# Four plain up-projection steps and eighteen seven-product steps in each feed-forward, in place of six and sixteen

### Which function is being tuned?

```
x = x + 0.5 * rmsnorm(swiglu(rmsnorm(x, f1_pre), f1_in, f1_out), f1_post)
...  # mixing layer
x = x + 0.5 * rmsnorm(swiglu(rmsnorm(x, f2_pre), f2_in, f2_out), f2_post)

def swiglu(h, w_in, w_out):
    gu = h @ w_in                  # (544, 1024) @ (1024, 5632)
    g, u = jnp.split(gu, 2, axis=-1)
    return (jax.nn.silu(g) * u) @ w_out   # (544, 2816) @ (2816, 1024)
```

### What was edited?

`PLAIN` goes from 6 to 4. Steps 4 and 5 of the first group of each feed-forward become mixed steps, ahead of `down0`; `plain_end` now stands around step 3. On ACT and DVE it now holds the front of the first mixed step in place of the splits for step 5 and for `down0`, and block 6 moves on DVE behind the second `mix_low`.

```diff
-PLAIN = GROUPS[0]
+PLAIN = 4
...
             def ffn(name, b, first):
-                product(f"{name}_down0", KD, 1, PLAIN, H, h_tiles(first))
+                up_mixed(f"{name}_up0", GROUPS[0], PLAIN)
+                product(f"{name}_down0", KD, 1, GROUPS[0], H, h_tiles(first))
                 for n in range(1, ENDS + 1):
-                    up_mixed(f"{name}_up{n}", GROUPS[n], n == 1)
+                    up_mixed(f"{name}_up{n}", GROUPS[n])
...
             def plain_end(name):
-                f, up0, down0, st = int(name == "f2"), f"{name}_up0", f"{name}_down0", Step(PLAIN - 1)
-                split(st, up0, ticket(st, up0)[0])
+                f, up0, st = int(name == "f2"), f"{name}_up0", Step(PLAIN - 1)
+                act.wait_ge(sig["psum_full"], ticket(st, up0)[0])
+                mix_front(up0, Step(PLAIN))
                 for n in range(3, 6):
                     act.wait_ge(sig["a_gone"], 3 * f + n - 2)
                     block_high(f, n)
-                split(Step(0), down0, ticket(Step(0), down0)[0])
+                mix_begin(up0, Step(PLAIN))
                 up_gate(up0, st)
                 up_high(up0, st)
                 block_high(f, 6)
-                act.wait_ge(sig["t_lo"], 7 * f + 4)
-                down_first(Step(0), *ticket(Step(0), down0))
...
-                mix_high(name, Step(0), 1)
-                steps(act, 0, n - 1, body)
+                mix_high(name, Step(first), 1)
+                steps(act, first, n - 1, body)
                 body(Step(n - 1), last=True)
...
             split(st, "f1_up0", ticket(st, "f1_up0")[0])
             up("f1_up0")(Step(1), *ticket(Step(1), "f1_up0"))
             block_high(0, 1)
-            split(Step(3), "f1_up0", ticket(Step(3), "f1_up0")[0])
             up("f1_up0")(st, *ticket(st, "f1_up0"))
             block_high(0, 2)
-            up("f1_up0")(Step(3), *ticket(Step(3), "f1_up0"))
-            stage("f1_up0", PLAIN, up("f1_up0"), first=4, end=PLAIN - 1)
             plain_end("f1")
...
-                mix_low(name, Step(0), 1)
-                steps(dve, 0, n - 1, body)
+                mix_low(name, Step(first), 1)
+                if first:
+                    block_low(int(name[:2] == "f2"), 6)
+                steps(dve, first, n - 1, body)
                 body(Step(n - 1), last=True)
...
                 t, quad, use = ticket(st, up0)
-                split(st, up0)
+                mix_front(up0, Step(PLAIN))
                 block_low(f, 3)
                 block_low(f, 4)
                 out_of(up0, j, st, t, quad, use)
+                mix_low(up0, Step(PLAIN), 0)
                 product_of(up0, st, quad, use)
-                split(Step(0), f"{name}_down0")
+                block_low(f, 5)
                 up_low(up0, st)
-                block_low(f, 5)
-                block_low(f, 6)
...
             block_difference(1, 0)
-            split_edge("f2_up0", 4)
             st = Step(2)
...
             block_sum(1, 0)
             block_sum(1, 1)
-            up("f2_up0", 4)(Step(3), *ticket(Step(3), "f2_up0"))
-            stage("f2_up0", PLAIN, up("f2_up0", 4), first=4, end=PLAIN - 1)
             block_low(1, 2)
```

More of the change, by code:

```diff
@@ L778, in plain_end, with up_mixed @@
                 dense(quad, placed(f"{name}_up0", st), 2, KD, A, gone=sig["a_gone"]).then_inc(sig["psum_full"], 1)
-            def up_mixed(name, n, begin):
+            def up_mixed(name, n, first=0):
                 f = name[:2]
@@ L813, in body @@
                     part(7, 6, 0, False, True).then_inc(sig["psum_full"], 1)
-                if begin:
-                    body(Step(0), 7 * (f == "f2"))
-                steps(pe, int(begin), n, body)
+                if first:
+                    body(Step(first), 7 * (f == "f2"))
+                    first += 1
+                steps(pe, first, n, body)
             def ffn(name, b, first):
-                product(f"{name}_down0", KD, 1, PLAIN, H, h_tiles(first))
+                up_mixed(f"{name}_up0", GROUPS[0], PLAIN)
+                product(f"{name}_down0", KD, 1, GROUPS[0], H, h_tiles(first))
                 for n in range(1, ENDS + 1):
-                    up_mixed(f"{name}_up{n}", GROUPS[n], n == 1)
+                    up_mixed(f"{name}_up{n}", GROUPS[n])
                     last = dict(loop=4, end=KD - 1 if b else KD - 2) if n == ENDS else {}
@@ L1467, in plain_end, with up_mixed @@
                 block_high(f, 6)
-                act.wait_ge(sig["t_lo"], 7 * f + 4)
-                down_first(Step(0), *ticket(Step(0), down0))
-            def up_mixed(name, n):
+            def up_mixed(name, n, first=0):
                 def body(st, last=False):
@@ L1498, in down_first @@
                 act.wait_ge(sig["sq_used"], 8)
+                if isinstance(st.i, int) and st.c == 0:
+                    act.wait_ge(sig["t_lo"], 7 * (use >= T0["f2_up0"] // 2) + 7)
                 fn(y[:, bass.ds(st.n, 1)].rearrange("p k a t -> p (k a) t"), banks(quad, 0, 2),
@@ L1514, in ffn @@
                 j = 2 * b + 1
-                stage(f"{name}_down0", KD, down_first, first=1, follow=f"{name}_up1")
+                up_mixed(f"{name}_up0", GROUPS[0], PLAIN)
+                stage(f"{name}_down0", KD, down_first, follow=f"{name}_up1")
                 for n in range(1, ENDS):
@@ L1802, in _ @@
             block_high(1, 2)
-            up("f2_up0")(Step(3), *ticket(Step(3), "f2_up0"))
-            stage("f2_up0", PLAIN, up("f2_up0"), first=4, end=PLAIN - 1)
             plain_end("f2")
@@ L2138, in ffn @@
             def ffn(name, b, after):
-                stage(f"{name}_down0", KD, lambda st, t, quad, use: None, first=1, follow=f"{name}_up1")
+                up_mixed(f"{name}_up0", GROUPS[0], PLAIN)
+                stage(f"{name}_down0", KD, lambda st, t, quad, use: None, follow=f"{name}_up1")
                 for n in range(1, ENDS):
@@ L2207, in _ @@
             up_low("f1_up0", st)
-            split(Step(3), "f1_up0")
             block_sum(0, 1)
-            up("f1_up0", 0)(Step(3), *ticket(Step(3), "f1_up0"))
-            stage("f1_up0", PLAIN, up("f1_up0", 0), first=4, end=PLAIN - 1)
             block_low(0, 2)
```

1 line of the change is left out of this document (removed).

### What did one profiled run look like?

How to read it: one execution, slowest core, us unless ns; L and a number is a source line. 1 busy time by engine, 2 the same in 40 slices (tenths; PEclk the granted TensorE clock), 3 DMA queues, 4 the chain that set the end, 5 groups by cost and what they waited for, 6 DMA issues and landing times.

```text
span 1183.2 us, 23057 instructions
## 1 busy us (share of the span) xinstructions
PE 1164.3 (98%) x9230; PEld 1123.5 (95%) x9230; DVE 778.9 (66%) x1075; ACT 548.2 (46%) x758; POOL 103.9 (9%) x138
## 2 busy tenths in 40 slices
PE   7999999999999999999999999999999999999997
PEld 6999999999999999999877699999999999999996
DVE  6853887368854965655378746873788358864666
ACT  6433555235543532212377745533555225553555
POOL 1500000000002012122050010000000000002102
PEclk9999999999999999999998999999999999999999
DMA  6213331242124032213056251113422233215202
GB/s 220 86 32 130 111 106 54 89 141 93 69 71 163 2 107 73 72 57 112 1 161 216 72 167 48 37 44 93 143 96 71 89 125 107 89 54 171 80 1 76
DMA packets 45404, 110.27 MB, mean 93 GB/s; under 512 B 5458, under 2 KB 11618, under 8 KB 45202
## 3 DMA queue, kind: packets, MB, share of 16 engines
q1 hardware_dynamic: 43522, 103.13, 26.0%
q0 software_dynamic: 1232, 5.01, 1.3%
q10 hardware_dynamic: 576, 1.08, 0.2%
HBM read 103.57 MB, written 5.64 MB: 92 GB/s over the span
## 4 chain that ended last, share of the span: by engine, by line
PE 93%; DVE 3%; ACT 2%; issue 1%; DMA 1%; ACTq 0%; DVEq 0%
PE PS L584 42%; PE PS L795 29%; PE PS L597 11%; PE PS L1087 2%; PE PS L911 1%; PE PS L765 1%; PE PS L618 1%; PE PS L938 1%; PE PS L1012 1%; DMA raw<-in_f_in 1%; PE PS L968 0%; ACT w_hi L1294 0%; PE PS L971 0%; PE PS L1118 0%; PE PS L1141 0%
## 5 line engine op out<-in xcount | busy, mean ns | idle before, releaser
L1294 ACT ACTIVATE w_hi<-raw 128x1024 fp32r<-128x1024 f32 (+2 forms) x77 | 93.2, 1211 | 159.0 <-PE PS L584 130.1
L1868 DVE TENSOR_TENSOR w_lo<-raw,w_hi 128x1024 fp32r<-128x1024 f32 (+2 forms) x76 | 108.9, 1433 | 81.4 <-ACT w_hi L1294 81.2
L795 PE MATMUL PS<-a_lo,w_hi 128*128 128x272 f32 x512 | 148.8, 291 | 0.0
L795 PE MATMUL PS<-a_hi,w_lo 128*128 128x272 f32 x512 | 147.7, 288 | 0.0
L584 PE MATMUL PS<-a_hi,w_hi 128*128 128x272 f32 x656 | 139.4, 294 | 8.4 <-DVE w_lo L2169 7.2
L795 PE MATMUL PS<-a_hi,w_hi 128*128 128x272 f32 x512 | 147.5, 288 | 0.0
L584 PE MATMUL PS<-a_lo,w_hi 128*128 128x272 f32 x656 | 136.9, 290 | 0.0
L584 PE MATMUL PS<-a_hi,w_lo 128*128 128x272 f32 x656 | 136.6, 290 | 0.0
L584 PE MATMUL PS<-h_hi,w_hi 128*128 128x272 f32 x576 | 119.6, 289 | 0.2
L584 PE MATMUL PS<-h_hi,w_lo 128*128 128x272 f32 x576 | 119.3, 289 | 0.0
L584 PE MATMUL PS<-h_lo,w_hi 128*128 128x272 f32 x576 | 118.9, 288 | 0.0
(11 more groups left out here) (471 smaller groups left out, 2621.5 us busy)
## 6 DMA issues: line engine op xcount, KB each, us to landing
raw<-in_f_in SPq DMA_DIRECT2D x86, 512.0 KB, 4.0
raw<-in_f_out SPq DMA_DIRECT2D x64, 256.0 KB, 2.7
raw<-in_w_rest SPq DMA_DIRECT2D x40, 256.0 KB, 2.9
raw<-in_f_out SPq DMA_DIRECT2D x32, 192.0 KB, 2.4
raw<-in_w_out SPq DMA_DIRECT2D x8, 512.0 KB, 4.6
raw<-in_ple_w_gate SPq DMA_DIRECT2D x8, 512.0 KB, 4.2
...
```

Source lines behind the costliest of these rows:

```text
L795: last = mm(PS[:, 4 * quad + bank, 0:HALF], w_[:, k * P:(k + 1) * P], a_[:, k, :], start=(start and k == 0 and i == 0), stop=(stop and k = ...
L1294: fn(pair[0][:, 0:width], raw[:, slot, 0:width], ACT.Copy).then_inc(sig["split_hi"], 1)
L1868: v.tensor_tensor(pair[1][:, 0:width], raw[:, slot, 0:width], pair[0][:, 0:width].bitcast(F32), ALU.subtract).then_inc(sig["split_lo"], 1)
```

### How long did it take before?

| | us |
|---|---|
| median of 3 runs | 1184.9 (1184.73 to 1186.62) |
| the profiled execution, its time | 1185.64 |
| its span, first to last instruction | 1183.2 |
| PE busy in it | 1164.3 (98%) |
| DVE busy | 778.9 (66%) |
| ACT busy | 548.2 (46%) |

### What happened to the run time?

Run time went up by 0.84%.

The changed kernel takes 1195.82 us (median of 4 runs, 1194.88 to 1197.66), the kernel before on the same chip 1184.82 (4 runs, 1183.59 to 1186.62). The ratio is 1.0084, with a 95% interval of 1.0071 to 1.0097: **0.84% slower**, 11.0 us. The prediction was 1195.9. The profiled execution of the changed kernel took 1194.88 us, with a span of 1192.5.

The account below looks back on a forecast made before the run. PE bounds the kernel (busy 1164.3 of 1183.2 us), but moved steps wait for DVE and ACT. Net of PE's saving, 2.6 + 8.4 = +11.0 us on 1184.9 gives 1195.9 us; range for 8 in 10: 1190.5 to 1200.5.

Parts of the forecast that it names:

- PE's saving, 4 x 1.46: Two steps in each feed-forward go from 96 to 84 matmuls, 12.05 to 10.59 us each: 5.8 us less PE work.
- First feed-forward, +2.6: Steps 4 and 5 there: 5.55 us of PE waits less 2 x 1.46 saved, so 2.6 us slower.
- Second feed-forward, +8.4: Steps 4 and 5 there, where DVE is already late: 11.25 us of waits less 2.9, so 8.4 us slower.
- The long wait: Ahead of step 4 in the second feed-forward, PE waits 6.95 us for DVE's front, which ends at 783.05.
- the snapshot's wait: At step 4's fifth product in the second feed-forward, PE waits 2.1 us for ACT's first snapshot.
- The clock fall: The 6.95 us wait surely brings half clock, up to 3.2 us lost; taken as 0, absorbed by later waits.
- a sign of being wrong: PE's products behind the 7 us wait being slow for longer than the waits behind them last.
- the fall in the mixing layer: After PE's 2.1 us wait, clock at 0.50 from 642.0 to about 648.4: 6.4 us, up to 3.2 us lost.
- the front is the only cost: Rival: ACT's row is shorter or step 5's front overlaps; +2.4 to +5.5 us, 1187.3 to 1190.4; chance 0.11.
- the waits are covered: Rival: DVE's fronts end by 59.65 and 776.15, the gain comes whole; -5.8 us, 1179.1; chance 0.04.
- the clock isn't absorbed: Rival: half rate through much of steps 4 and 5 in both feed-forwards; +3 to +6 us more, 1199 to 1202; chance 0.17.
- the fall at each of four waits: By the Trainium skill's rule, nothing absorbed, up to 3.2 us more at each of four waits over a microsecond.

Follow-up runs that it names:

- e5: Changed kernel with one weight sum repeated four more times on DVE ahead of step 4's front, in each feed-forward: 1202.41 us, ratio 1.0134 to the kernel before.
- e11: Changed kernel with DVE's low parts of blocks 3 to 6 made for only 136 of 1088 columns: 1191.80 us, ratio 1.0048 to the kernel before.
- e3: Changed kernel with step 4's front moved on DVE and ACT ahead of the last block sums, in both feed-forwards: 1194.76 us, ratio 1.0081 to the kernel before.
- e4: Changed kernel with step 4's first snapshot on ACT moved right behind step 3's silu, ahead of `h_hi` and block 6: 1196.56 us, ratio 1.0083 to before.

### Why was the prediction right, step by step?

**PE's saving, 4 x 1.46.** Right: 48 matmuls fewer, and step 5, which runs without a wait, took 10.70 us from 75.92 to 86.62, 0.1 us more than one in a steady row.

**First feed-forward, +2.6.** The waits were to be 1.25, 0.3, 2.2, 0.5 and 1.3; measured were 1.18, none, 1.79, 0.16 and 1.19. The listed waits are 1.2 us shorter in all, and still step 5 ended where it was put: 26.61 us after the end of step 3 against 24.08, +2.5. The rest is in step 4: 75.92 - 61.19 less its waits of 1.79, 0.16 and 1.19 is 11.6 us, not 10.6. Around each hand-over PE loses some tenths that the list doesn't name as idle: a matmul lasts 0.29 us in the records and the next begins 0.125 behind it, so the first 0.16 us or so of a stop aren't in the list, by an estimate from these two figures up to 0.7 us for the four stops from the fourth product to step 5. I had them inside the waits. The clock stood at 1.00 throughout, as the sum took it. The end was right because both were reckoned from DVE's and ScalarE's rows, not from PE's.

**Second feed-forward, +8.4.** The long wait is 6.98 us, against 6.95. From the end of step 3 to `down0` 32.41 us against 24.08: +8.3. The mis-sized term is the snapshot's wait, 2.1 forecast and 0.27 measured, and it shows how the clock's cost was absorbed. Windows of 1 us of the changed kernel: stretch, us, busy by engine (instructions), clock, DMA share, GB/s.

```profile
781.00:782.00 1.00, 0.00 (x0) 0.00 (x0) 0.97 (x3) 1.00 (x3) 0.00 (x0) 0.74 0.00 0
782.00:783.00 1.00, 0.00 (x0) 0.00 (x0) 1.00 (x2) 1.00 (x3) 0.00 (x0) 0.50 0.00 0
...
787.00:788.00 1.00, 1.00 (x6) 1.00 (x6) 1.00 (x3) 0.66 (x1) 0.49 (x1) 0.50 0.07 15
788.00:789.00 1.00, 1.00 (x9) 1.00 (x8) 1.00 (x2) 0.00 (x0) 0.00 (x0) 0.84 0.85 169
```

PE worked at 0.50 (1.2 GHz) from 784.28 to about 788.3 and came to the fifth product 1.5 us later after step 4's start than in the first feed-forward, where it waited 1.79. It found 0.27 left to wait. Step 4 took 14.74 us here and 14.73 there. **The clock fall was sure, as said, and cost nothing.** Two runs bound this. In e5 the half clock lasted until about 799.2, 6 us of work, and step 4 took 14.75 us again (793.08 to 807.83). In e11, where DVE's row no longer covered it, step 4 took 12.48 us in the second feed-forward (783.23 to 795.71), at half clock until about 787.3, and 11.77 in the first at full clock: 0.7 us came out. (The 11.77 hold 0.4 us of waits and the 12.48 none, so the slow products took 1.1 us longer.)

The prediction named it a sign of being wrong if the products behind the 7 us wait were slow for longer than the waits behind them last. Taken by its words the sign came: they were slow for 4.0 us, and those waits last 3.1 us in the first feed-forward, where nothing was slow. It asked for the wrong quantity. What counts is the time lost, 1.5 us up to the fifth product, against the 1.79 us of wait that stood there. Its row for the fall in the mixing layer was also read short: by the earlier trace rows the half clock lasted until 648.8, not 648.4, so 6.8 us and up to 3.4 lost.

**A term that I hadn't.** Both stretches give back 0.37 us behind step 5: `down0` took 36.45 us before and 36.08 after. Two rows of the kernel before show most of it, PE's and DVE's:

```profile
87.16 0.41 PE L584 MATMUL PS<-h_hi,w_lo 128*128 128x272 f32 x2
87.66 0.52 PE L584 MATMUL PS<-h_hi,w_hi 128*128 128x272 f32 x2
```

```profile
86.88 0.72 DVE L1989 TENSOR_TENSOR h_lo<-work,h_hi 128x544 fp32r<-128x544 f32 x1
```

Such a pair of rows stands 0.25 us apart elsewhere, here 0.50: PE was held up for the last `h_lo`, which ended at 87.60. In the changed kernel it ends at 89.76, 3.1 us behind PE's end as forecast, and isn't late. So the stretches are +2.2 and +8.0 where +2.5 and +8.3 come to `down0`. With it the sum would have been 10.3 us, 1195.2; the median lies 0.6 us above, and the executions of this kernel span 2.8 us. That the forecast of 1195.9 met 1195.82 to 0.1 us is in part luck: the stretches came out 0.9 us below the sum, and the medians 0.9 us above the stretches.

**The rivals.** That the front is the only cost falls with e3 and e4: a wait that is taken away comes back at the next item. (Its price was added up wrong: half of the other waits is 4.3 us, which makes +6.7 and 1191.6, not +5.5 and 1190.4.) That the waits are covered falls with the list of waits. That the clock isn't absorbed falls with the equal step 4 and with e5, and the fall at each of four waits did not come: in these two places the changed kernel's clock fell once, in the wait of 6.98 us, and stood at 1.00 from 60 to 86 and from 788.4 to 810 us. What the prediction treated as a chain of separate waits is better read as one row: DVE's work between its hand-overs. e5 puts a price of one for one on work added to it; of some 4 us taken away in e11, 3.0 and 2.4 came back before ScalarE and PE became the bound.

**Not settled.** The medians of the changed kernel and of before differ by 0.9 us more than the stretches do, those of e3 by 2.1 less. Nothing in the traces is tied to that, and no run was made for it. Each version has one profiled execution, so the stretches have no interval of their own; where two versions run the same order in a feed-forward, they agree to 0.1 us.
